# Plain float32 products on column tiles of TensorE in place of split weights, in a hybrid attention and SwiGLU block

## The chip, the cores and the metric

The kernel runs on all 8 cores of one Trainium2 chip, every core with its own copy of the program and no exchange between them. The metric is the device time of the slowest core, in microseconds. Three runs of the kernel before gave 972.9, 972.4 and 968.0 us, a median of 972.4.

## The reference

One layer of a diffusion block over 512 latent tokens and 256 context tokens, model width 2048, all in float32. Cut to what is computed:

```
mod   = silu(c)     @ w_ada + b_ada            # six rows of 2048: shift, scale, gate for each half
mod_c = silu(c_ctx) @ w_ada + b_ada
h  = rms_norm(x,   g_mix_pre) * (1 + sc1) + sh1
hc = rms_norm(ctx, g_mix_pre) * (1 + csc1) + csh1
p  = h @ w_in                                   # 2048 x 4096: keys/values 1024, queries 1536, conv 1536
pc = hc @ w_in[:, :1024]                        # context: keys and values only
oa = attention(6 query heads over 2 key heads: qk-norm, 2-D rotary, context and latent keys)
ob = attention(6 query heads over 2 key heads: rotary, window of 128, a sink logit per head)
oc = g_post * depthwise_conv3(g_pre * val)      # 512 channels
y  = concat(oa, ob, oc) @ w_out
x1 = x + gt1 * rms_norm(y, g_mix_post)
h2 = rms_norm(x1, g_ffn_pre) * (1 + sc2) + sh2
out = x1 + gt2 * rms_norm((silu(h2 @ w_gate) * (h2 @ w_up)) @ w_down, g_ffn_post)   # hidden width 5632
```

## The kernel before

Each core makes 64 of the 512 output rows. Keys and values it computes for all 768 tokens itself, the rest for its 64 tokens (66 for the convolution). So every core reads every weight once, 300 MB in all.

The weights come as "units", nearly all of 1 MiB (128 partitions x 2048 float32), in one stream that SyncE issues in program order: `STREAM` lists it, items ("w", u) for units that TensorE multiplies and ("a", n) for blocks of `w_ada` that VectorE multiplies. `rings()` gives each item the slot (a `stage` tile of 8 KB per partition) whose last item lies furthest back in the stream, among those that are alive at that point (`SLOT_LIVES`), and SyncE waits until that last item has been used. From the end of the first stage to the query stage five slots are alive, so there the item m of the stream waits until the item m-5 is used. SyncE issues in order: a load that waits holds back all behind it.

The units in order, by number: 0 to `U_KV` = 32 are the first two blocks of `w_ada` (shift and scale of the first half), then 4 units of `w_in` for keys and values of group B (to `U_A`), 4 for group A (to `U_Q`), 16 for queries (to `U_C`), 16 for the convolution (to `U_O`), 16 of `w_out` (to `U_G`), 88 of `w_gate` and `w_up` (to `U_D`) and those of `w_down`. I call the stage from `U_KV` to `U_Q` the KV stage.

The kernel before multiplies in the type fp32r, one pass of TensorE, and keeps float32's precision by splitting: ScalarE copies each unit rounded to fp32r (`split_hi`, `whi`), VectorE subtracts (`split_lo`, `wlo`), and TensorE multiplies by both. The tokens are split as well: their two parts lie side by side as 2 x 64 columns of the weights register of TensorE (`two`, later folded into one by a product with `fold`), or are multiplied apart (`three`). A slot is free once `lo_ready` says that VectorE has read it. The four other blocks of `w_ada` never reach TensorE as units: VectorE adds them up, scaled by the entries of silu(c), into `acc` (`ada_steps`), 64 steps, and TensorE sums `acc` over the partitions.

In the KV stage VectorE takes the stream's items in the stream's own order: after the split of a unit come the `ADA_STEPS` of that unit, and the loads stand in the stream in the same places. ScalarE meanwhile makes the modulated tokens h chunk by chunk (lines 697 and 699) and rounds them, VectorE subtracts (line 1061).

Gate and up units hold two chunks of 512 columns of both matrices, so a partition's row of such a load is 2 KB; those of `w_ada`, `w_out` and `w_down` are 8 KB but for the last chunks, those of queries and convolution 6 KB.

Of the kernel before, what the change touches and what calls it, by code (L numbers as in the profile page):

```python
# [40 lines left out]
U_G = U_O + KC  # L55
GROUPS = FFN // BANK
U_D = U_G + GROUPS * 8
BANKS = D // BANK


def projection(chunks, pieces):


    units = [(k, 1, 0, D) for k in range(chunks - 4)]
    for bank in range(BANKS):
        k = chunks - 4
        for n in pieces[bank]:
            units.append((k, n, BANK * bank, BANK))
            k += n
    return units  # L70


OUT = projection(KC, ((4,), (4,), (4,), (4,)))
DOWN = projection(FFN // P, ((2, 2), (2, 2), (1, 1, 1, 1), (1, 1, 1, 1)))


O_PLAIN = (3,)
D_PLAIN = (2, 3)
Y_ORDER = (0, 1, 3, 2)
assert len(OUT) == KC  # L80
U_END = U_D + len(DOWN)

O_LAST = [U_O + max(n for n, unit in enumerate(OUT) if unit[2] == BANK * b and unit[3] == BANK) for b in range(BANKS)]
D_LAST = [U_D + max(n for n, unit in enumerate(DOWN) if unit[2] == BANK * b and unit[3] == BANK) for b in range(BANKS)]
QCOLS = QC

# [28 lines left out]
ADA_Q = (0, 1, 0, 0, 0, 0, 0, 0, 0, 0, 0, 0, 0, 0, 0, 0)  # L120
# [7 lines left out]
U_ATT = U_C + 8
U_COLS = U_A + 1
K_COLS = 1
ACT_EDGE = 1
K_SLOT = 2
K_SLOT2 = 11
K_SLOT3 = 6
K_GATE = 1
PE_KEYS = (13, 5)  # L140
PE_Q = 5
ACT_KSQ, ACT_KROOT, ACT_KNORM = 3, 5, 6
ACT_KEYS = (16, 9)
DVE_KSUM, DVE_KROOT, DVE_MODS = 3, 4, 10
ACT_Z, ACT_CHI = 1, 6
DVE_CONV, DVE_CLO, DVE_GATE = 1, 12, 2


def stream():

    order, n = [("w", u) for u in range(U_KV + 1)], 0

    def ada(count):
        nonlocal n
        order.extend(("a", n + i) for i in range(count))
        n += count

    ada(sum(ADA_PRE))
    for k in range(KC):
        ada(ADA_H[k])  # L160
        order.extend(("w", u) for u in H_UNITS[k])
    for u in range(U_KV + 4, U_END):
# [11 lines left out]


def rings():


# [12 lines left out]
    split, split_before, last_split = [], [], {}
    for u in range(U_END):
        if u < U_KV:
            h = u % 3
        elif u < U_Q:
            h = u % 2
        elif u < U_G:
            h = (0, 1, 3)[(u - U_Q) % 3]
        else:
            h = (0, 1, 3, 4)[(u - U_G) % 4]  # L200
        split.append(h)
        split_before.append(last_split.get(h))
        last_split[h] = u
    return slot, fill, before, split, split_before


SLOT, FILL, BEFORE, SPLIT, SPLIT_BEFORE = rings()
# [1498 lines left out]
```

## Time and profile before

| what | value |
|---|---|
| median of 3 runs | 972.4 us (968.0 to 972.9) |
| the profiled execution, slowest core (4) | span 974.7 us |
| spans of the 8 cores | 960.9 to 974.7 us |
| TensorE matmul busy | 724.2 us, 74% |
| VectorE busy | 727.7 us, 75% |
| ScalarE busy | 534.7 us, 55% |
| queue of SyncE's loads | 296.38 MB, 93.2% of 16 DMA engines |
| moved in all | 300.40 MB, mean 308 GB/s |

The span runs from the first to the last instruction of the slowest core. Busy shares are averages over stages with different limits. "DMA share" is the mean busy share of the core's 16 DMA engines in a stretch, GB/s what they moved, PEclk the granted TensorE clock (1.00 is 2.4 GHz, 0.50 is 1.2 GHz).

### The profile page before, as it was taken

How to read it: one execution, taken by the hardware profiler on the slowest of the kernel's cores; microseconds unless marked ns; L12 is line 12 of the kernel's file. 1: busy time of each engine (PE TensorE's matmuls, PEld its weight loads, DVE VectorE, ACT ScalarE, POOL GpSimd, SP SyncE). 2: the span in 40 equal slices, each digit the busy share in tenths (PEclk: the TensorE clock that was granted, in tenths of full speed). 3: DMA queues.
4: the chain of work that ended last, by engine and by line, in shares of the span. 5: the costliest groups of instructions: out<-in, count | busy, mean ns of one | idle time of the engine just before them, and what ended most of it. 6: DMA issues, size and time to landing. Idle time of an engine off the chain costs nothing.

```text
span 974.7 us, 7816 instructions; the slowest of 8 cores (960.9 to 974.7 us)
## 1 busy us (share of the span) xinstructions
PE 724.2 (74%) x2931; PEld 505.4 (52%) x2931; DVE 727.7 (75%) x512; ACT 534.7 (55%) x459; POOL 51.8 (5%) x46
## 2 busy tenths in 40 slices
PE   2467969986986686996765867666677866898876
PEld 1345748764865443663343755454455545554443
DVE  2457979987677279675898897767776777797777
ACT  3689869401005364764435745555566656666665
POOL 2000002330000620000000000000000000000000
PEclk9879989997895697997787899999999899999999
DMA  7999999999999499899999999999999999999993
GB/s 251 330 342 343 341 295 292 320 338 326 327 332 296 155 267 325 292 313 295 326 334 296 328 318 316 315 312 311 314 311 311 317 313 328 329 343 346 338 337 106
DMA packets 86277, 300.40 MB, mean 308 GB/s; under 512 B 6772, under 2 KB 8608, under 8 KB 66208
## 3 DMA queue, kind: packets, MB, share of 16 engines
q1 hardware_dynamic: 83872, 296.38, 93.2%
q10 hardware_dynamic: 1888, 2.46, 1.1%
q0 software_dynamic: 480, 1.07, 0.5%
q8 instruction: 23, 0.38, 0.1%
q14 instruction: 14, 0.11, 0.0%
HBM read 299.36 MB, written 0.52 MB: 308 GB/s over the span
## 4 chain that ended last, share of the span: by engine, by line
DMA 48%; DVE 21%; PE 9%; SPq 9%; ACT 7%; issue 4%; POOL 1%; ACTq 1%; DVEq 0%
DMA stage<-in_w_up 16%; DMA stage<-in_w_ada 14%; DMA stage<-in_w_down 11%; DVE wlo L942 10%; SPq L565 8%; DVE acc L984 6%; ACT whi L634 5%; DMA stage<-in_w_in 3%; DMA mask<-in_mask 2%; DMA gprow<-in_g_mix_post 2%; PE PS L1306 1%; PE PS L1307 1%; PE PS L1308 1%; PE PS L1505 1%; PE PS L1595 1%
## 5 line engine op out<-in xcount | busy, mean ns | idle before, releaser
L942 DVE TENSOR_TENSOR wlo<-stage,whi 128x2048 fp32r<-128x2048 f32 (+3 forms) x228 | 488.7, 2153 | 188.5 <-ACT whi L634 188.1
L634 ACT ACTIVATE whi<-stage 128x2048 fp32r<-128x2048 f32 (+3 forms) x228 | 407.1, 1791 | 369.7 <-DMA stage<-in_w_in 110.8
L1632 PE MATMUL PS<-whi,h2s 128*128 128x512 f32 x352 | 152.9, 434 | 80.8 <-DVE wlo L942 78.4
L1633 PE MATMUL PS<-wlo,h2s 128*128 128x512 f32 x352 | 144.4, 410 | 0.0
L1632 PEld LDWEIGHTS PS<-whi,h2s 128*128 128x128 f32 x352 | 69.4, 197 | 123.8 <-DVE wlo L942 108.4
L984 DVE SCALAR_TENSOR_TENSOR acc<-stage,sil,acc 128x2048 f32<-128x2048 f32 x45 | 107.3, 2385 | 9.5 <-DMA stage<-in_w_ada 9.0
L1351 PE MATMUL PS<-whi,silp 128*128 128x512 f32 x128 | 58.8, 460 | 36.3 <-DVE wlo L942 36.2
L1633 PEld LDWEIGHTS PS<-wlo,h2s 128*128 128x128 f32 x352 | 70.1, 199 | 13.0
L1306 PE MATMUL PS<-whi,hhi 128*128 128x512 f32 x160 | 65.7, 410 | 12.9 <-DVE hlo L1061 7.9
L1307 PE MATMUL PS<-wlo,hhi 128*128 128x512 f32 x160 | 65.0, 406 | 0.0
L1308 PE MATMUL PS<-whi,hlo 128*128 128x512 f32 x160 | 64.8, 405 | 0.0
L1352 PE MATMUL PS<-wlo,silp 128*128 128x512 f32 x128 | 55.8, 436 | 0.0
L1351 PEld LDWEIGHTS PS<-whi,silp 128*128 128x128 f32 x128 | 26.7, 209 | 49.4 <-DVE wlo L942 31.1
L1312 PE MATMUL PS<-whi,hid 128*128 128x512 f32 x88 | 38.6, 439 | 18.0 <-DVE wlo L942 17.8
L1312 PE MATMUL PS<-whi,o 128*128 128x512 f32 x48 | 24.5, 510 | 25.9 <-DVE wlo L942 20.9
L1306 PEld LDWEIGHTS PS<-whi,hhi 128*128 128x128 f32 x160 | 31.9, 199 | 22.2 <-issue 7.1
L984 DVE SCALAR_TENSOR_TENSOR acc_first<-stage,sil,acc_first 128x2048 f32<-128x2048 f32 x15 | 35.3, 2350 | 5.4 <-DMA stage<-in_w_ada 4.8
L1312 PE MATMUL PS<-whi,own 128*128 128x512 f32 x48 | 26.1, 543 | 16.1 <-ACT rawA L634 9.0
L1312 PEld LDWEIGHTS PS<-whi,hid 128*128 128x128 f32 x88 | 16.5, 187 | 39.3 <-DVE wlo L942 36.2
L1308 PEld LDWEIGHTS PS<-whi,hlo 128*128 128x128 f32 x160 | 31.6, 198 | 7.0
L1307 PEld LDWEIGHTS PS<-wlo,hhi 128*128 128x128 f32 x160 | 31.7, 198 | 6.7
L1306 PE MATMUL PS<-whi,hid 128*64 128x512 f32 x88 | 34.7, 394 | 0.0
(225 smaller groups left out, 915.6 us busy)
## 6 DMA issues: line engine op xcount, KB each, us to landing
stage<-in_w_ada SPq DMA_DIRECT2D x96, 1024.0 KB, 12.6
stage<-in_w_gate SPq DMA_DIRECT2D x88, 512.0 KB, 12.2
stage<-in_w_up SPq DMA_DIRECT2D x88, 512.0 KB, 14.3
stage<-in_w_down SPq DMA_DIRECT2D x40, 1024.0 KB, 20.6
stage<-in_w_in SPq DMA_DIRECT2D x32, 768.0 KB, 11.1
stage<-in_w_out SPq DMA_DIRECT2D x16, 1024.0 KB, 9.3
stage<-in_w_in SPq DMA_DIRECT2D x8, 1024.0 KB, 11.9
xtok<-in_x SPq DMA_DIRECT2D x4, 1024.0 KB, 19.7
```

The source lines that it names most:

```text
L565: sp.dma_start(dst[:, :, w, :], src[:, 2 * i:2 * i + 2, BANK * g:BANK * g + BANK])\
L634: return nc.scalar.activation(dst, src, ACT.Copy)
L942: nc.vector.tensor_tensor(wlo[SPLIT[u]][:, 0:n], stage[SLOT["w", u]][:, 0:n], w.bitcast(F32), ALU.subtract)\
L984: nc.vector.scalar_tensor_tensor(s[:], w[:], sil[:, k:k + 1], s[:], ALU.mult, ALU.add)\
L1306: mm(dst, x_hi, w_hi, start=start, stop=False)
L1307: mm(dst, x_hi, w_lo, start=False, stop=False)
L1308: return mm(dst, x_lo, w_hi, start=False, stop=stop)
L1312: mm(dst, x, w[0], start=start, stop=False)
L1351: mm(PS[:, s, :], c4, w_hi, start=(k == 0), stop=False)
L1352: last = mm(PS[:, s, :], c4, w_lo, start=False, stop=(k == KC - 1))
L1632: mm(dst, h2s[:, k, :], w_hi, start=(k == 0), stop=False)
L1633: last = mm(dst, h2s[:, k, :], w_lo, start=False, stop=(k == KC - 1))
```

## The change

All products of up to 64 tokens are made in plain float32 straight from the slot, with no split of weights or tokens. The helper `halves` writes a product of 64 tokens into PSUM partitions 0 to 63 for the left half of the columns and 64 to 127 for the right half, that is on two column tiles of TensorE, alternately; the first stage uses four column tiles of 32, and the convolution four as well. Only the 8 units of the KV stage are still split, with `whi` and `wlo` in two pairs. Results of 64 tokens lie in memory as 128 partitions x 1024 from then on, and the norms' sums are added over the two halves by a product (`add_up`). The memory of the splits becomes slots: 10 in the first stage, 5 in the KV stage, 12 to 16 later. Gate and up are loaded chunk by chunk with rows of 2048 or 1536 columns. The gate block of the second half (`w_ada` columns from 5 D) becomes 16 units of TensorE, `U_P` to `U_G`, so `ada_steps` has 48 steps. Its loads are placed in the stream by `ADA_BEFORE`, its steps in VectorE's program by `ADA_H`, `ADA_KV` and the calls after them.

The diff, cut to the stream, the slots, the products and the waits:

```diff
-ADA_BLOCKS = (3, 4, 2, 5)
-ADA_H = (1, 0, 1, 1, 0, 1, 1, 0, 1, 1, 2, 1, 1, 1, 0, 0)
-ADA_KV = (11, 1, 5, 12)
...
+GROUPS = ((0, 2048), (2048, 2048), (4096, 1536))
+ADA_BLOCKS = (3, 4, 2)
+ADA_BEFORE = {U_KV + 1: 3, U_KV + 2: 4, U_KV + 3: 4, U_A: 4, U_A + 1: 5, U_A + 2: 5, U_A + 3: 5, U_Q: 5}
+ADA_BEFORE.update({U_Q + 2 * n + 1: 2 for n in range(6)})
+H_AT = (0, 5, 10)
+ADA_H = (1, 1, 0, 1, 0, 1, 1, 0, 1, 1, 0, 1, 1, 0, 1, 1)
+ADA_KV = (5, 5, 5, 4)
...
-SLOT_LIVES = ([(s, 0, U_END) for s in range(4)] + [(4, 0, U_KV), (5, 0, U_KV), (6, U_KV - 2, U_END), (7, U_Q + 14, U_END)] +
...
+SLOT_LIVES = ([(s, 0, U_END, None) for s in range(5)] + [(s, 0, U_KV, None) for s in range(5, 10)] +
+              [(s, U_Q + 2, U_END, "kv_used") for s in (5, 6, 7, 8, 11, 12, 13)] +
+              [(9, U_Q + 15, U_END, "ada_first_used")] +
+              [(s, U_O + 6, U_END, "attended") for s in (14, 15)] + [(10, U_P + 2, U_END, "gate_used")])
...
+                if before == "a":
                     sp.wait_ge(ada_used, n + 1)
+                elif before == "w":
+                    if U_KV <= n < U_Q:
+                        sp.wait_ge(lo_ready, n - U_KV + 1)
+                    else:
+                        sp.wait_ge(unit_used, n + 1)
...
-                    g, i = divmod(u - U_G, 8)
-                    dst = stage[s][:, :].rearrange("p (k w n) -> p k w n", k=2, w=2)
-                    for w, src in enumerate((v_gate, v_up)):
-                        sp.dma_start(dst[:, :, w, :], src[:, 2 * i:2 * i + 2, BANK * g:BANK * g + BANK])\
-                            .then_inc(stage_in[s], 16)
+                    g, k = divmod(u - U_G, KC)
+                    n, width = GROUPS[g // 2]
+                    load(to[:, 0:width], (v_gate, v_up)[g % 2][:, k, n:n + width])
...
+            def split_hi(n):
+                u = U_KV + n
+                s = SLOT["w", u]
                 act.wait_ge(stage_in[s], 16 * FILL["w", u])
+                if n >= 2:
+                    act.wait_ge(unit_used, u - 1)
+                copy_(whi[n % 2][:], stage[s][:]).then_inc(hi_ready, 1)
...
+            for n in range(4, 8):
+                split_lo(n)
+                ada_steps(ADA_KV[n - 4])
...
+            def arrived(u):
+                s = SLOT["w", u]
+                pe.wait_ge(stage_in[s], 16 * FILL["w", u])
+                return stage[s]
+
+            def halves(bank, x, w, width, start, stop):
+
+                n = width // 4
+                for b in range(2):
+                    for h in range(2):
+                        c = 2 * n * h + n * b
+                        last = mm(PS[half_rows(h), bank + b, 0:n], x, w[:, c:c + n], start=start, stop=stop)
+                return last
...
-                for s in range(4):
-                    w_hi, w_lo = w_of(u, BANK * s)
-                    mm(PS[:, s, :], c4, w_hi, start=(k == 0), stop=False)
-                    last = mm(PS[:, s, :], c4, w_lo, start=False, stop=(k == KC - 1))
+                for j in range(4):
+                    last = mm(PS[32 * j:32 * j + 32, b, :], silp[:, k, :], w[:, BANK * j:BANK * j + BANK],
+                              start=(k == 0), stop=(k == KC - 1))
...
+                for b, parts in enumerate((((0, 0), (1, 0), (0, 2), (2, 0)), ((0, 1), (1, 1), (1, 2), (2, 2)))):
+                    for j, (part, n) in enumerate(parts):
+                        rows_ = slice(32 * j, 32 * j + (2 if part == 2 else 32))
+                        last = mm(PS[rows_, C_BANK + b, :], x[part], w[:, BANK * n:BANK * n + BANK],
+                                  start=(k == 0), stop=(k == KC - 1))
...
+                halves(HID_BANK[b], h2[:, k, :], arrived(u), GROUPS[g][1], k == 0, k == KC - 1).then_inc(unit_used, 1)
```

How the loads stand in SyncE's row and how VectorE takes them, in the KV stage. `in_w_in` is a unit, `in_w_ada` a block for VectorE, `stage_51` the slot. Before, SyncE, about the second and third unit of group A:

```order
L541 DMA stage_50<-in_w_ada 128x2048 [waits ada_used]
L541 DMA stage_51<-in_w_ada 128x2048 [waits ada_used]
L541 DMA stage_52<-in_w_ada 128x2048 [waits ada_used]
L541 DMA stage_49<-in_w_ada 128x2048 [waits ada_used]
L553 DMA stage_55<-in_w_in 128x4x512 [waits ada_used]
L541 DMA stage_50<-in_w_ada 128x2048 [waits ada_used]
L553 DMA stage_51<-in_w_in 128x4x512 [waits ada_used]
L541 DMA stage_52<-in_w_ada 128x2048 [waits ada_used]
L541 DMA stage_49<-in_w_ada 128x2048 [waits ada_used]
```

Units (L553) stand between blocks (L541); these loads wait for blocks to be used (`ada_used`). VectorE, which takes the same slots:

```order
L984 SCALAR_TENSOR_TENSOR acc_first<-stage_50,sil,acc_first 128x2048 [waits ada_used,stage_in1]
L984 SCALAR_TENSOR_TENSOR acc_first<-stage_51,sil,acc_first 128x2048 [waits ada_used,stage_in2]
L984 SCALAR_TENSOR_TENSOR acc_first<-stage_52,sil,acc_first 128x2048 [waits ada_used,stage_in3]
L984 SCALAR_TENSOR_TENSOR acc_first<-stage_49,sil,acc_first 128x2048 [waits ada_used,stage_in0]
L1077 COPY rawB<-PS 128x512 [waits unit_used]
L1077 COPY rawB<-PS 128x512
L942 TENSOR_TENSOR wlo_69<-stage_55,whi_64 128x2048 [waits hi_ready]
L984 SCALAR_TENSOR_TENSOR acc_first<-stage_50,sil,acc_first 128x2048 [waits ada_used,stage_in1]
L942 TENSOR_TENSOR wlo_68<-stage_51,whi_63 128x2048 [waits hi_ready]
L984 SCALAR_TENSOR_TENSOR acc_first<-stage_52,sil,acc_first 128x2048 [waits ada_used,stage_in3]
```

VectorE takes the slots in the order in which SyncE fills them: 50, 51, 52, 49, then the unit in 55, then 50, the unit in 51, and 52. Now, SyncE at the same place:

```order
L404 DMA stage_52<-in_w_ada 128x2048 [waits ada_used]
L404 DMA stage_53<-in_w_ada 128x2048 [waits ada_used]
L404 DMA stage_49<-in_w_ada 128x2048 [waits ada_used]
L404 DMA stage_50<-in_w_ada 128x2048 [waits lo_ready]
L404 DMA stage_51<-in_w_in 128x4x512 [waits ada_used]
L404 DMA stage_52<-in_w_ada 128x2048 [waits ada_used]
L404 DMA stage_53<-in_w_ada 128x2048 [waits ada_used]
L404 DMA stage_49<-in_w_ada 128x2048 [waits ada_used]
L404 DMA stage_50<-in_w_ada 128x2048 [waits ada_used]
L404 DMA stage_51<-in_w_ada 128x2048 [waits lo_ready]
L404 DMA stage_52<-in_w_in 128x4x512 [waits ada_used]
```

Five loads now stand between one unit and the next, and the last of them waits for the split of the unit before (`lo_ready`). VectorE at that place:

```order
L781 SCALAR_TENSOR_TENSOR acc<-stage_49,sil,acc 128x2048 [waits ada_used,stage_in0]
L781 SCALAR_TENSOR_TENSOR acc<-stage_51,sil,acc 128x2048 [waits ada_used,stage_in2]
L863 COPY rawB<-PS 128x512 [waits unit_used]
L863 COPY rawB<-PS 128x512
L739 TENSOR_TENSOR wlo_68<-stage_51,whi_66 128x2048 [waits hi_ready]
L779 TENSOR_SCALAR acc_first<-stage_52,sil 128x2048 [waits unit_used,ada_used,stage_in3]
L781 SCALAR_TENSOR_TENSOR acc_first<-stage_53,sil,acc_first 128x2048 [waits ada_used,stage_in4]
L781 SCALAR_TENSOR_TENSOR acc_first<-stage_49,sil,acc_first 128x2048 [waits ada_used,stage_in0]
L781 SCALAR_TENSOR_TENSOR acc_first<-stage_50,sil,acc_first 128x2048 [waits ada_used,stage_in1]
L781 SCALAR_TENSOR_TENSOR acc_first<-stage_52,sil,acc_first 128x2048 [waits ada_used,stage_in3]
L739 TENSOR_TENSOR wlo_67<-stage_52,whi_65 128x2048 [waits hi_ready]
```

The unit in `stage_51` is loaded behind the blocks in 52, 53, 49 and 50, but VectorE takes it first and these four after it; the next unit, in 52, waits for the slot of a block that comes later still.

TensorE, in the gate and up stage, one unit and the start of the next. Before:

```order
L1632 MATMUL PS<-whi_63,h2s 128x512 [waits lo_ready,h2_lo]
L1633 MATMUL PS<-wlo_68,h2s 128x512
L1632 MATMUL PS<-whi_63,h2s 128x512
L1633 MATMUL PS<-wlo_68,h2s 128x512
L1632 MATMUL PS<-whi_63,h2s 128x512
L1633 MATMUL PS<-wlo_68,h2s 128x512
L1632 MATMUL PS<-whi_63,h2s 128x512
L1633 MATMUL PS<-wlo_68,h2s 128x512
L1632 MATMUL PS<-whi_64,h2s 128x512 [waits lo_ready]
```

Each unit opens with a wait on VectorE's split (`lo_ready`). Now, with the products into 64 partitions each:

```order
L1041 MATMUL PS<-stage_56,h_112 64x512 [waits stage_in7,h2_t]
L1041 MATMUL PS<-stage_56,h_112 64x512 x3
L1041 MATMUL PS<-stage_57,h_112 64x512 [waits stage_in8]
L1041 MATMUL PS<-stage_57,h_112 64x512 x3
```

Eight products of 128 x 512 with a wait on VectorE's split became four of 64 x 512, on two column tiles in turn, with a wait on the load itself.

## Rows read from the trace of the kernel before

**Rows 1.** The page: span, busy TensorE and VectorE, the 40 slices of DMA.
```profile
span 974.7 us, 7816 instructions; the slowest of 8 cores (960.9 to 974.7 us)
...
PE 724.2 (74%) x2931; PEld 505.4 (52%) x2931; DVE 727.7 (75%) x512; ACT 534.7 (55%) x459; POOL 51.8 (5%) x46
...
DMA  7999999999999499899999999999999999999993
GB/s 251 330 342 343 341 295 292 320 338 326 327 332 296 155 267 325 292 313 295 326 334 296 328 318 316 315 312 311 314 311 311 317 313 328 329 343 346 338 337 106
```

**Rows 2.** Windows of core 4, by stage; the columns stand in the first line.
```profile
core 4: us, PE busy (x) PEld busy (x) DVE busy (x) ACT busy (x) POOL busy (x), PEclk, DMA share, GB/s
0.00:126.00 126.00, 80.80 (x338) 58.66 (x338) 78.27 (x62) 89.33 (x65) 5.91 (x16) 0.92 0.95 321
134.00:288.00 154.00, 131.72 (x562) 106.26 (x562) 126.59 (x74) 50.95 (x61) 21.66 (x10) 0.90 0.97 319
288.00:350.00 62.00, 36.65 (x115) 28.14 (x116) 35.21 (x26) 29.57 (x35) 23.12 (x18) 0.67 0.71 233
...
0.00:323.00 323.00, 241.40 (x1000) 188.03 (x1000) 233.21 (x157) 162.22 (x156) 27.57 (x26) 0.88 0.96 318
323.00:963.00 640.00, 478.76 (x1916) 315.46 (x1916) 487.13 (x339) 369.54 (x296) 24.20 (x20) 0.92 0.96 308
```

**Rows 3.** Windows in which one row width fills the queue: 8, 8, 2, 8, 6 KB.
```profile
20.00:120.00 100.00, 72.86 (x305) 52.84 (x305) 69.04 (x52) 77.91 (x57) 0.00 (x0) 0.90 0.99 338
40.00:100.00 60.00, 42.63 (x171) 30.10 (x170) 40.25 (x32) 49.66 (x36) 0.00 (x0) 0.86 1.00 344
600.00:800.00 200.00, 144.20 (x604) 104.47 (x603) 144.84 (x82) 121.15 (x82) 0.00 (x0) 0.96 1.00 313
840.00:940.00 100.00, 87.05 (x346) 50.46 (x347) 78.71 (x43) 63.89 (x37) 0.00 (x0) 1.00 0.99 339
363.00:383.00 20.00, 11.03 (x32) 5.30 (x30) 16.70 (x18) 9.80 (x8) 0.00 (x0) 0.83 1.00 332
```

**Rows 4.** Timeline, TensorE: start, length; plain float32 scores on two column tiles.
```profile
402.71 1.08 PE L1473 MATMUL PS<-kT,qT 128*64 128x512 f32 x4
403.62 0.61 PE L1474 MATMUL PS<-kT,qT 128*64 128x256 f32 x4
404.16 0.33 PE L1494 MATMUL PS<-ident,prob 128*128 128x128 f32 x1
```

**Rows 5.** Timeline, TensorE: the same scores on the whole array, one instruction each.
```profile
394.42 1.02 PE L1473 MATMUL PS<-kT,qT 128*128 128x512 f32 x2
395.27 0.59 PE L1474 MATMUL PS<-kT,qT 128*128 128x256 f32 x2
```

**Rows 6.** Timeline, TensorE's weight loads (PEld) for the scores of rows 4.
```profile
402.71 0.20 PEld L1473 LDWEIGHTS PS<-kT,qT 128*64 128x64 f32 x4 [0.41 <-issue]
403.20 0.15 PEld L1474 LDWEIGHTS PS<-kT,qT 128*64 128x64 f32 x2 [0.28 <-issue]
```

**Rows 7.** Timeline, TensorE: products in fp32r back to back.
```profile
466.67 0.39 PE L1312 MATMUL PS<-whi,o 128*128 128x512 f32 x1
466.90 0.40 PE L1313 MATMUL PS<-wlo,o 128*128 128x512 f32 x1
```

**Rows 8.** Groups of VectorE and ScalarE between 134 and 288 us: count, busy, mean.
```profile
L984 DVE SCALAR_TENSOR_TENSOR acc_first<-stage,sil,acc_first 128x2048 f32<-128x2048 f32 x15 | 35.3, 2350 | 5.4 <-DMA stage<-in_w_ada 4.8
L942 DVE TENSOR_TENSOR wlo<-stage,whi 128x2048 fp32r<-128x2048 f32 x8 | 18.3, 2287 | 12.1 <-ACT whi L634 12.1
L1061 DVE TENSOR_TENSOR hlo<-xT,hhi 128x768 fp32r<-128x768 f32 x16 | 15.8, 999 | 3.0 <-ACT hhi L634 3.0
L634 ACT ACTIVATE whi<-stage 128x2048 fp32r<-128x2048 f32 x8 | 15.3, 1910 | 57.6 <-DMA stage<-in_w_in 57.4 <-PE PS L1313 0.2
```

**Rows 9.** Loads into slots issued from 130 to 200 us; a unit's issue and its split.
```profile
DMA to landing us min/median/max: 6.3/8.7/12.9
...
164.37 0.38 SPq L553 DMA_DIRECT2D stage<-in_w_in  x1
...
173.59 1.92 ACT L634 ACTIVATE whi<-stage 128x2048 fp32r<-128x2048 f32 x1 [0.35 <-DMA stage<-in_w_in]
```

**Rows 10.** Timeline: the end of the first stage and of the kernel.
```profile
133.54 0.39 PE L1352 MATMUL PS<-wlo,silp 128*128 128x512 f32 x1
...
140.09 0.81 ACT L697 ACTIVATE xT<-xT,modc,gain 128x512 f32<-128x512 f32 x1 [3.32 <-DVE gain L1026]
...
966.63 0.39 PE L1308 MATMUL PS<-whi,hid 128*64 128x512 f32 x1
```

More of the change, by code:

```diff
@@ L54 @@
 U_O = U_C + KC
[L55 to L85, printed above, removed]
+U_P = U_O + KC
+U_G = U_P + KC
+GROUPS = ((0, 2048), (2048, 2048), (4096, 1536))
+U_D = U_G + 2 * KC * len(GROUPS)
+U_END = U_D + FFN // P
 EDGE_TILE = 2
@@ L132 @@
[L132 to L146, printed above, removed]
-def stream():
[L151 to L162, printed above, removed]
+Q_BANK, C_BANK, Y_BANK, P_BANK, CT_BANK, SUM_BANK, GATE_BANK = 3, 0, 2, 0, 4, 4, 6
@@ new lines @@
+HID_BANK = (2, 0)
+HID_TURN = (4, 6)
+F_BANK = 2
+ADA_BLOCKS = (3, 4, 2)
+ADA_END = len(ADA_BLOCKS) * KC
+ADA_BEFORE = {U_KV + 1: 3, U_KV + 2: 4, U_KV + 3: 4, U_A: 4, U_A + 1: 5, U_A + 2: 5, U_A + 3: 5, U_Q: 5}
+ADA_BEFORE.update({U_Q + 2 * n + 1: 2 for n in range(6)})
+ADA_BEFORE[U_Q + 13] = ADA_END - sum(ADA_BEFORE.values())
+H_AT = (0, 5, 10)
+ADA_H = (1, 1, 0, 1, 0, 1, 1, 0, 1, 1, 0, 1, 1, 0, 1, 1)
+ADA_KV = (5, 5, 5, 4)
+def stream():
+    order, n = [], 0
+    for u in range(U_END):
+        for _ in range(ADA_BEFORE.get(u, 0)):
+            order.append(("a", n))
+            n += 1
@@ L181, in rings @@
     place["w", U_END] = len(STREAM)
-    lives = [[s, place["w", first] if first else -1, place["w", end], ("life", s, first)] for s, first, end in SLOT_LIVES]
+    lives = [[s, place["w", first] if first else -1, place["w", end], ("life", gate)] for s, first, end, gate in SLOT_LIVES]
     for n, item in enumerate(STREAM):
@@ L186, in rings @@
         assert free < n, item
-        kind, u = item
-        fills[s] = fills.get(s, 0) + (2 if kind == "w" and U_G <= u < U_D else 1)
+        fills[s] = fills.get(s, 0) + 1
         slot[item], fill[item], before[item] = s, fills[s], last
         life[1], life[3] = n, item
[L191 to L207, printed above, removed]
+    return slot, fill, before
+SLOT, FILL, BEFORE = rings()
 TILES = ((slice(0, 2), {0: (0, P)}), (slice(3, 5), {1: (0, P)}), (slice(2, 6, 3), {0: (0, OWN), 1: (OWN, OWN)}),
@@ L693, in _ @@
+            scale_x(0)
+            square_x(3)
+            keep_x(0)
+            square_x(4)
+            keep_x(1)
+            keep_x(2)
+            square_x(5)
+            scale_x(1)
+            for t in range(3, TT):
+                keep_x(t)
+            split_hi(0)
             act.wait_ge(mods, 6)
@@ L1296, in _ @@
+            dve.wait_ge(g_kept, 1)
+            gate(F_BANK, grow2, f_sq, f_gated)
+            rsqrt_rows(USE_F, 2)
+            dve.wait_ge(f_gated, 2)
+            for b in range(2):
+                f = slice(BANK * b, BANK * b + BANK)
+                nc.vector.scalar_tensor_tensor(x1[:, f], yg[:, f], tss[:, 2, 3:4], x1[:, f], ALU.mult, ALU.add)\
                     .then_inc(o_made, 1)
@@ L1551, in project @@
-            def project(u, unit, chunks, x_of, plain):
-                k0, count, n, cols = unit
-                for k in range(k0, k0 + count):
-                    first, end = k == 0, k == chunks - 1
-                    for c in range(0, cols, BANK):
-                        bank, w, x = (n + c) // BANK, w_of(u, cols * (k - k0) + c), x_of(k)
-                        if bank in plain:
-                            last = three(PS[0:OWN, bank, :], (x[:, 0:OWN], x[:, OWN:P]), w, first, end)
-                        else:
-                            last = two(PS[:, bank, :], x, w, first, end)
-                last.then_inc(unit_used, 1)
@@ L1563, in o_parts @@
[L1563 to L1575 removed]
+            pe.wait_ge(o_kept, len(TILES))
@@ new lines, in add_up, with turn_x1 @@
+            def add_up(n):
+                for b in range(2):
+                    last = mm(PS[:, SUM_BANK, n:n + 1], pairs[:].rearrange("p h t -> p (h t)"), tss[:, n, b:b + 1],
+                              start=(b == 0), stop=(b == 1))
+                last.then_inc(summed, 1)
+            def turn_x1():
+                pe.wait_ge(diag_made, 1)
+                for n in range(2):
+                    for i in range(4):
+                        k = 4 * n + i
+                        last = mm(PS[:, GATE_BANK + n, P * i:P * i + P], x1[:, P * k:P * k + P], diag[:], start=True, stop=True)
+                    last.then_inc(h2_turned, 1)
```

1068 lines of the change are left out of this document (401 added, 667 removed).

## Prediction

> **What bounds the kernel now.** First the page: the digits of DMA are 9 almost everywhere and 300.4 MB move at 308 GB/s, while TensorE and VectorE are busy for only three quarters of the span [rows 1]. Then the windows by stage, which tell where loads stop: their queue is full (share 0.95 to 0.97) in the first stage, in the KV stage and from 323 us to the end; the one hole is 288 to 350 us, at share 0.71 and 233 GB/s [rows 2]. Then windows in which one row width fills the queue. At the same share of 0.99 or 1.00 it moves 338, 344 and 339 GB/s with rows of 8 KB, 332 with 6 KB and 313 with the 2 KB of gate and up [rows 3]. So the kernel is bound by its loads, and a unit (1.0486 MB) comes every 3.1 us. An engine counts only where it keeps slots from coming free. The trace's span of 974.7 us lies 2.3 us above the median of 972.4; I sum against 974.7 and multiply by 0.998 at the end.
>
> **Products on column tiles.** The attention of the kernel before has such products already. Two instructions of 512 plain float32 columns, on different column tiles, take from 402.71 to 403.62 us together: 0.91 us for four passes [rows 4]. One such instruction on the whole array takes 0.85 us (394.42 to 395.27) [rows 5], so two column tiles do run at once. A unit has two such pairs: 1.8 us, against 8 x 0.23 = 1.84 us for eight fp32r products now [rows 7]. Both are below the 3.1 us of its load, so TensorE changes nothing in the stages of 64 tokens. At half the clock it would be near 3.6 us, above the 3.1; between 323 and 963 us the granted clock was 0.92 of 2.4 GHz, though [rows 2]. Four column tiles at once stand in no row. The lower bound is all four at once (0.9 us a unit in the first stage, 1.75 a unit of the convolution with its eight products), the upper is two by two (1.8 and 3.5 us). I take the lower side, being nearer to what rows 4 do with two, and keep 3.5 for a rival.
>
> The Trainium skill speaks against this: in "TensorE: Matmul & The Clock Gate", Part 3, a weight load overlaps products in flight only when its row group differs, and column tiles share all row groups. Here four weight loads of 64 columns for four products ran within the 0.91 us and the second group's loads began before the first group's products ended [rows 6], so this trace doesn't bear it out for column tiles; by the rule, each unit would pay its eight loads besides eight passes, and be TensorE-bound.
>
> **The splits that go.** Some 220 copies of 1.91 us leave ScalarE and as many subtractions of 2.29 us leave VectorE [rows 8], 420 and 500 us of work. None of it sets the end, since the queue is full beside it. Their gain is memory: more slots. The 16 steps of the fourth block of `w_ada` (2.35 us each [rows 8]) go to TensorE at 1.8 us, hidden too.
>
> **First stage.** Loads of 40.4 MB at 321 GB/s end it at 126 us [rows 2]. Before, its last product ended only at 133.5 and the first chunk of h began at 140.1 [rows 10]. Without split the last unit is multiplied at once, so h begins at 130 to 134. The next-but-one unit, w33, is the fifth load behind: 126 + 5 x 3.1 = 141.5 us, split by 145.
>
> **KV stage: the turn for the worse.** Slots stay five. In SyncE's order 3, 7, 11, 15, 20, 25 and 30 blocks precede the second to eighth unit of the stage; in VectorE's order only 1, 4, 7, 11, 16, 21 and 26 do. VectorE stops for a unit while four slots hold landed blocks that stand behind that unit in its program. So nothing loads from the unit's landing until its split is done and the next steps free slots. Rounds, from split to split:
> - split: ScalarE's copy 1.9 and the subtraction 2.3, 4.2 us [rows 8];
> - the loads after it: 3.1 each but the last, whose time from issue to landing is 6.3 us at the shortest (median 8.7) [rows 9]. One unit of w_in issued at 164.37 was copied at 173.59, 9.2 us [rows 9];
> - ahead of them VectorE's steps that free the slots: 2.35 each, plus the subtraction of a chunk of h at 1.0 [rows 8].
>
> For the three rounds of group B the slot that matters comes after two, three and four steps with h (3.35 each, and 0.9 of small work): 7.6, 10.9, 14.3, each plus 3.1 + 6.3 and 4.2: 21.3, 24.6 and 28.0 us. The next three rounds have one step and six loads: 2.35 + 5 x 3.1 + 6.3 + 4.2 = 28.4 us each. From 145: 145 + 73.9 + 85.2 = 304 us for the last split; TensorE's 72 products of it at 0.23 us [rows 7] make 321 us, against 288 before. Some 79 items have landed by then, 83 to 84 MB with the rest, against 318 GB/s x 323 us = 102.7 MB before [rows 2]. The kernel is 19 MB, or 57 us, behind. ScalarE, slack before (57.6 us of its idle time are waits for loads [rows 8]), doesn't shorten this.
>
> **After it.** Rings of 12 to 16 slots hold 40 us of loads. That covers the chain over k-norm, queries and attention which made the hole of 288 to 350 us [rows 2], and no VectorE split holds a slot. I count the queue full from 321: 300.4 - 83.5 = 216.9 MB. At 338 GB/s, 642 us; about 50 MB of it at the 332 of 6 KB rows adds 3, small loads 1: last landing 967 us. Here the wide rows earn: the 92 MB of gate and up take 273 us at 338 instead of 295 at 313 [rows 3]. A bound on the good side is 344 GB/s for all (631 us), on the bad side 332 (653 us).
>
> The Trainium skill ("DMA: Bandwidth & Descriptors", Specifications) puts the shortest transfer at line rate at 512 B or more, by which 2 KB rows would lose nothing. Rows 3 disagree, 313 against 338 at the same share; by the rule those 22 us would not be gained.
>
> **The end.** From the last product's start at 966.63 to the end at 974.7 there are 8 us [rows 1, 10]; plus a unit of 1.8: 967 + 1.8 + 7.7 = 976.5. Times 0.998: **974 us**. Losses of some 35 us in the KV stage and 19 MB, gains of 22 us of row width, 24 us of the hole, 7 at the first stage: nearly level.
>
> **Rivals.**
> 1. *TensorE becomes the bound* (slower). If column tiles don't overlap under load, a MiB costs 8 x 0.43 = 3.4 us, above 3.1, the point from which it decides. 176 MiB follow U_Q: 605 us, with 110 of convolution and 40 of attention: 321 + 755 + 8 = 1084. At half clock for a whole stage: up to +70. Against it: rows 4 and 5, and the clock of 0.92 to 1.00 in long stages.
> 2. *Four column tiles run two by two* (slower). The convolution then costs 16 x 1.75 = 28 us more of TensorE, just when the rings are used up by k-norm and attention. It decides once TensorE is over 40 us behind the loads; of 28 I count 15 to 24 uncovered: 989 to 998.
> 3. *The rounds are shorter and the queue faster* (faster). If loads into an empty queue land 3 us sooner than I count, six rounds give 18 us; 344 GB/s for the rest gives 11: 945 to 960. For it: 344 held for 60 us [rows 3]. Against: 6.3 was the shortest of all landings.
> 4. *The mismatch of orders costs nothing* (faster), because SyncE's loads get ahead as before. Then 974 - 57 = 917. Against: each waits for a slot that VectorE hasn't freed.
> 5. *Row width isn't what gives 313* (slower): something in the stage does, and 2 KB to 8 KB changes nothing: 974 + 22 = 996.
>
> **Chances.** Level as forecast 0.62, with its own range of 956 to 992; rival 1 0.06, rival 2 0.09, rival 3 0.14, rival 4 0.05, rival 5 0.04. A measurement can tell about 0.5% from no change, so faster is under 967.5 and slower over 977.3. Within the level case I put 0.12 faster, 0.28 same, 0.22 slower: the rounds are built of shortest landings, so errors there go rather up. In all, faster 0.12 + 0.14 + 0.05 = 0.31, same 0.28, slower 0.22 + 0.06 + 0.09 + 0.04 = 0.41. The range is 948 to 1000; below lies rival 4 with the edge of rival 3, above rival 1 with the tail of the level case, 0.2 in all.
>
> **What the changed profile would show.** DMA digits of 6 or 7 from 140 to 305 us, some 220 GB/s there, with VectorE's idle time put down to `whi` or `in_w_in`; a last split near 304 us; if those digits are 9, the KV step is wrong. From 321 us on digits of 9, no hole, and 338 GB/s in gate and up, where 313 would mean rival 5. Gate and up units of four products in 1.8 us; 3.4 and a TensorE share near 1.00 would mean rival 1. Units of the convolution of 1.75 us, or 3.5 for rival 2. I am wrong altogether if the loads pause after 350 us for more than 10 us, or if the KV stage ends before 295 us.

## The result and the profile after

The changed kernel took 998.0 us (989.6 to 998.6 in four runs) against 972.7 for the kernel before: a ratio of 1.0247, with a 95% interval of 1.0203 to 1.0292. It is slower, where I forecast 974 and "nearly level"; the range of 948 to 1000 holds the time, by 2 us. Ratios here and below compare executions in which no die ran clearly longer than the other at a lower granted clock; "VectorE's order altered" below has one such execution (its three others took 943 to 944 us), and so no interval. The page of the profiled execution (its two rows of 40 slices hold against those of [rows 1]):

```profile
span 995.8 us, 6909 instructions; the slowest of 8 cores (969.1 to 995.8 us)
...
PE 664.3 (67%) x2969; PEld 287.5 (29%) x2969; DVE 206.7 (21%) x218; ACT 129.0 (13%) x185; POOL 55.0 (6%) x47
...
DMA  7999996567666989999999999999999999999993
GB/s 248 339 338 341 331 308 169 169 211 250 205 200 198 302 261 338 331 337 339 298 317 334 341 340 336 341 343 337 340 342 335 338 341 329 342 342 331 343 341 142
```

VectorE went from 727.7 to 206.7 us of work and ScalarE from 534.7 to 129.0, and the kernel got slower. The digits of DMA tell where: seven slices, 150 to 320 us, stand at 5 to 7. Behind them the rates are above those of before, 340 where 313 stood. The slowest core's windows (core 7; columns as in rows 2):

```profile
0.00:126.00 126.00, 65.64 (x350) 19.62 (x350) 11.69 (x30) 33.82 (x36) 6.11 (x16) 0.83 0.95 319
134.00:322.00 188.00, 146.19 (x507) 117.81 (x508) 100.83 (x57) 46.85 (x58) 15.82 (x9) 0.72 0.67 207
322.00:500.00 178.00, 129.27 (x696) 58.60 (x696) 69.35 (x88) 32.09 (x64) 33.13 (x22) 0.74 0.97 315
500.00:980.00 480.00, 312.69 (x1380) 88.60 (x1376) 19.06 (x30) 11.70 (x20) 0.00 (x0) 1.00 0.99 337
```

The KV stage moves 207 GB/s at a share of 0.67, where before it was 319 at 0.97 [rows 2]. From 500 us on the queue is full at 337. The same queue from 134 to 320 us, in slices of 4.65 us, core 7:

```profile
DMA  9981999308993039894059997069998029999109
GB/s 329 329 311 30 245 258 251 137 9 247 277 257 118 0 122 289 270 292 155 4 201 273 314 289 277 0 211 257 275 312 303 0 67 291 303 314 318 60 14 268
```

Each unit leaves a slice at or near zero. One round on the engines (timelines of VectorE, of SyncE's issues and of ScalarE, core 7; start, length):

```profile
252.03 2.29 DVE L739 TENSOR_TENSOR wlo<-stage,whi 128x2048 fp32r<-128x2048 f32 x1 [13.79 <-ACT whi L510]
254.24 1.28 DVE L779 TENSOR_SCALAR acc_first<-stage,sil 128x2048 f32<-128x2048 f32 x1
255.63 9.72 DVE L781 SCALAR_TENSOR_TENSOR acc_first<-stage,sil,acc_first 128x2048 f32<-128x2048 f32 x4
280.55 2.29 DVE L739 TENSOR_TENSOR wlo<-stage,whi 128x2048 fp32r<-128x2048 f32 x1 [15.20 <-ACT whi L510]
```

```profile
255.55 8.51 SPq L404 DMA_DIRECT2D stage<-in_w_ada  x5
265.37 0.38 SPq L404 DMA_DIRECT2D stage<-in_w_in  x1
```

```profile
278.60 1.91 ACT L510 ACTIVATE whi<-stage 128x2048 fp32r<-128x2048 f32 x1 [26.12 <-DMA stage<-in_w_in]
```

VectorE takes its five blocks in 11 us, frees a slot with each, then stands idle for 15.2 us until ScalarE has copied the next unit, which itself waited for the load issued at 265.37. That load is the sixth in the queue and lands 13 us later; behind it SyncE issues nothing, since the next slot belongs to a block behind the unit in VectorE's program. That the bracket names ScalarE, not a DMA, is the last link only: ScalarE's own row says what it waited for.

### The profile page after: what moved, and what is told of

It reads as the page before. It is cut to its first block, busy times and chain, and to the rows that moved or that the text cites. A ratio compares the mean times of both kernels' runs of the same rounds, so it can differ in the third digit from the quotient of the medians.

```text
span 995.8 us, 6909 instructions; the slowest of 8 cores (969.1 to 995.8 us)
## 1 busy us (share of the span) xinstructions
PE 664.3 (67%) x2969; PEld 287.5 (29%) x2969; DVE 206.7 (21%) x218; ACT 129.0 (13%) x185; POOL 55.0 (6%) x47
## 4 chain that ended last, share of the span: by engine, by line
DMA 74%; PE 10%; DVE 9%; ACT 2%; issue 2%; SPq 1%; ACTq 1%; DVEq 0%
DMA stage<-in_w_ada 18%; DMA stage<-in_w_up 15%; DMA stage<-in_w_down 13%; DMA stage<-in_w_gate 13%; DMA stage<-in_w_in 12%; DVE acc L781 4%; DMA stage<-in_w_out 3%; PE PS L1041 3%; DVE acc_first L781 2%; PE PS L1138 2%; ACT whi L510 1%; ACTq L597 1%; SPq L404 1%; PE PS L1215 1%; DVE wlo L739 1%
## 5 line engine op out<-in xcount | busy, mean ns | idle before, releaser
L1041 PE MATMUL PS<-stage,h 128*64 128x512 f32 (+1 forms) x768 | 173.7, 574 | 94.6 <-DMA stage<-in_w_gate 48.7
L1041 PE MATMUL PS<-stage,hid 128*64 128x512 f32 x352 | 85.2, 605 | 49.8 <-DMA stage<-in_w_down 49.8
L1041 PEld LDWEIGHTS PS<-stage,h 128*64 128x64 f32 x768 | 47.5, 137 | 218.2 <-DMA stage<-in_w_gate 79.4
L1021 PE MATMUL PS<-whi,hhi 128*128 128x512 f32 x160 | 76.5, 478 | 44.5 <-DVE wlo L739 23.6
L1071 PE MATMUL PS<-stage,silp 128*32 128x512 f32 x256 | 51.9, 896 | 54.9 <-DMA stage<-in_w_ada 54.9
L781 DVE SCALAR_TENSOR_TENSOR acc<-stage,sil,acc 128x2048 f32<-128x2048 f32 x30 | 73.4, 2448 | 35.4 <-DMA stage<-in_w_ada 34.5
L1041 PE MATMUL PS<-stage,own 128*64 128x384 f32 x128 | 39.4, 764 | 45.8 <-DMA stage<-in_w_in 45.8
L1021 PEld LDWEIGHTS PS<-whi,hhi 128*128 128x128 f32 x160 | 38.2, 239 | 56.6 <-DVE wlo L739 25.2
L1041 PEld LDWEIGHTS PS<-stage,hid 128*64 128x64 f32 x352 | 21.5, 136 | 112.6 <-DMA stage<-in_w_down 82.2
L1041 PE MATMUL PS<-stage,silb 128*64 128x512 f32 x128 | 31.0, 605 | 16.7 <-DMA stage<-in_w_ada 16.6
L1041 PE MATMUL PS<-stage,oT 128*64 128x512 f32 x128 | 30.8, 621 | 7.6 <-DMA stage<-in_w_out 7.6
L1138 PE MATMUL PS<-stage,own 128*32 128x512 f32 (+1 forms) x256 | 33.4, 654 | 0.6 <-DMA stage<-in_w_in 0.4
## 6 DMA issues: line engine op xcount, KB each, us to landing
stage<-in_w_in SPq DMA_DIRECT2D x32, 768.0 KB, 26.6
stage<-in_w_gate SPq DMA_DIRECT2D x16, 768.0 KB, 29.4
```

The costliest lines, as they stand in the source:

```text
L781: nc.vector.scalar_tensor_tensor(s[:], w[:], sil[:, k:k + 1], s[:], ALU.mult, ALU.add)\
L1021: mm(dst, x_hi, w_hi, start=start, stop=False)
L1041: last = mm(PS[half_rows(h), bank + b, 0:n], x, w[:, c:c + n], start=start, stop=stop)
L1071: last = mm(PS[32 * j:32 * j + 32, b, :], silp[:, k, :], w[:, BANK * j:BANK * j + BANK], start=(k == 0), stop=(k == KC - 1))
L1138: last = mm(PS[rows_, C_BANK + b, :], x[part], w[:, BANK * n:BANK * n + BANK], start=(k == 0), stop=(k == KC - 1))
```

## Experiments

The "lead" of a unit is the number of blocks that SyncE loads ahead of it and VectorE takes only behind it; in the changed kernel it is 2, 3 and then 4. "Aligned" below is the changed kernel with one line of numbers altered, so that every lead is 0. Ratios are to the kernel before, run on the same chip.

**1. Which order, or what else, starves the queue?** Four kernels. The aligned one:

```diff
-ADA_BEFORE = {U_KV + 1: 3, U_KV + 2: 4, U_KV + 3: 4, U_A: 4, U_A + 1: 5, U_A + 2: 5, U_A + 3: 5, U_Q: 5}
+ADA_BEFORE = {U_KV + 1: 1, U_KV + 2: 3, U_KV + 3: 3, U_A: 4, U_A + 1: 5, U_A + 2: 5, U_A + 3: 5, U_Q: 6}
```

> The changed kernel with its loads of w_ada in the KV stage placed where VectorE takes them (1, 4, 7, 11, 16, 21 and 26 blocks ahead of the units instead of 3, 7, 11, 15, 20, 25 and 30); nothing else is changed, and the bytes are the same. Theory (the mismatch of the two orders starves the queue): the stage from 134 to 320 us, now 207 GB/s, goes back to about 320, the last split to 265-285 us, and the time falls by 55 to 70 us, to 930-943, below the kernel before. Rival (TensorE's lower clock in the stage, or VectorE's own work there, is what stretches it): the last split stays near 310 us and the time within 10 us of 998.

Measured: 931.7 us (930.7 to 940.9), ratio 0.957 (0.952 to 0.963). The windows of its core 0:

```profile
134.00:268.00 134.00, 126.67 (x546) 102.06 (x546) 108.37 (x60) 48.20 (x61) 22.08 (x9) 0.96 0.99 321
...
500.00:700.00 200.00, 129.29 (x540) 34.25 (x536) 4.90 (x4) 4.10 (x4) 0.00 (x0) 0.99 0.99 339
```

and VectorE's wait ahead of a split there:

```profile
242.27 2.29 DVE L739 TENSOR_TENSOR wlo<-stage,whi 128x2048 fp32r<-128x2048 f32 x1 [3.46 <-ACT whi L510]
```

The stage's 321 GB/s are back, the last split starts at 242 us in place of 310 (earlier than I expected), and VectorE waits 3.5 us for a split where it waited 15.2. The granted clock rose with it, from 0.72 to 0.96. Since only numbers of the stream were changed, the low clock isn't what starved the queue.

The other order altered instead:

```diff
-ADA_H = (1, 1, 0, 1, 0, 1, 1, 0, 1, 1, 0, 1, 1, 0, 1, 1)
-ADA_KV = (5, 5, 5, 4)
+ADA_H = (3, 1, 1, 0, 1, 1, 1, 1, 1, 1, 0, 1, 1, 1, 1, 0)
+ADA_KV = (5, 5, 5, 5)
```

> The same mismatch removed from the other side: SyncE's order stays as in the changed kernel, VectorE takes 3, 7, 11, 15, 20, 25 and 30 blocks ahead of its units' splits (ADA_H and ADA_KV). Theory: as in the first, 930-945 us; the KV stage ends up to 9 us later than there, since more steps stand ahead of the splits, and later rings hide that. If it is the place of the loads in the stream that matters and not the agreement of the orders: near 998.

Measured: 929.0 us in the one execution that can be compared (span 927.0), without an interval; it agrees with the 931.7 of aligned. So neither place of the loads is better by itself, as far as one execution tells: what counts is that both orders agree.

A lead of two blocks at every unit (`ADA_BEFORE` of 3, 3, 3, 4, 5, 5, 5 and 6):

> The lead of the loads over VectorE's order cut to two blocks at each unit (after: 2, 3, 4, 4, 4, 4, 4). Theory: while VectorE waits for a unit, three of five slots can still load, so the idle stretch of the queue shrinks but doesn't vanish: about halfway, 955-975 us, DMA 260-290 GB/s in the stage. If the agreement has to be exact (any lead costs the whole round): near 998. If two slots of slack cover it all: 930-943.

Measured: 960.6 us, ratio 0.985 (0.982 to 0.988), between the two; its core 0 moves 252 GB/s from 134 to 290 us at a share of 0.76. The loss grows with the lead: leads of 0, of 2 and of up to 4 give ratios of 0.957, 0.985 and 1.025.

And the kernel before, with a lead put in after its stream is built:

```diff
     assert n == ADA_END, n
+    for u, lead in zip(range(U_Q - 1, U_KV, -1), (4, 3, 4, 3, 4, 3, 2)):
+        at = order.index(("w", u))
+        while lead and order[at + 1][0] == "a":
+            order[at], order[at + 1] = order[at + 1], order[at]
+            at += 1
+            lead -= 1
```

> The kernel BEFORE, its split products and its slots untouched, with such a lead put into its stream: the units of the KV stage stand 2, 3, 4, 3, 4, 3 and 4 blocks later among the loads than in VectorE's program. Theory: the same starvation in another kernel, 50 to 60 us slower than before, 1020-1035. Rival (the loss belongs to something else the change does in that stage, slots or plain products): 970-980.

Measured: 1036.6 us, ratio 1.062 (1.058 to 1.067): 61 us lost, a little more than I expected. Its KV stage (window of core 5):

```profile
134.00:340.00 206.00, 136.03 (x553) 108.56 (x553) 115.56 (x70) 51.07 (x61) 13.40 (x10) 0.80 0.66 215
```

The share of 0.66 is that of the changed kernel (0.67), with none of its other edits. The four together show the cause: undone from either side (from VectorE's in one execution), halved, and brought about alone elsewhere.

**2. Row width.** Gate and up of the aligned kernel in rows of 2 and 1.5 KB (the values then stand in other places, and the output is not the reference's):

```diff
-                    load(to[:, 0:width], (v_gate, v_up)[g % 2][:, k, n:n + width])
+                    q, c = divmod(k, 4)
+                    part = width // 4
+                    load(to[:, 0:width].rearrange("p (k n) -> p k n", k=4),
+                         (v_gate, v_up)[g % 2][:, 4 * q:4 * q + 4, n + part * c:n + part * c + part])
```

> The aligned kernel (931.7 us) with gate and up loaded as blocks of four chunks by a quarter of the columns, so rows of 2 KB and 1.5 KB instead of 8 and 6; each byte is still loaded once, TensorE multiplies the same number of columns, but the values stand in other places, so the output isn't the reference's. Theory (the row width sets the rate): gate and up at 310 to 315 GB/s at a full share instead of 338, +20 to +26 us, 952 to 958. Rival (another thing in that stage of the kernel before, its splits or its two DMA calls a unit, gave 313): 338 GB/s and 928 to 935.

Measured: 962.8 us, ratio 0.982 (0.978 to 0.987), against 0.957 and 0.959 in two series of aligned on other chips: 2.4 to 2.5%, some 24 us. Its slower core 3, in gate and up and then in the 8-KB rows of down:

```profile
540.00:700.00 160.00, 95.54 (x400) 25.89 (x400) 2.45 (x2) 4.09 (x4) 0.00 (x0) 0.99 0.99 312
840.00:900.00 60.00, 36.80 (x154) 9.21 (x152) 0.00 (x0) 0.00 (x0) 0.00 (x0) 1.00 1.00 337
```

312 GB/s at a share of 0.99, with VectorE idle beside it: it is the rows, not the splits. (That the time is 963, above the 952 to 958 expected, is mostly the chip's: the kernel before took 980.9 us there, not 975.1, and 0.982 of 975.1 is 958.)

**3. Column tiles.** The changed kernel with the loops over `h` and `b` in `halves` swapped.

> The changed kernel with the products of a unit in the other order: both of the left column tile, then both of the right (in halves, the loops h and b swapped). Theory (column tiles work at once, products on one tile one after the other): a unit of gate or up takes 2.6 to 3.4 us of TensorE instead of 1.94, still at or under the 3.1 of its load unless 3.4, so the time is 998 to 1010. Rival (the tiles don't matter for the time of a product, the rows of 1.94 come from elsewhere): 1.94 us again.

Measured: 997.2 us in one run. First a unit of the changed kernel, then two units of this one:

```profile
700.56 1.94 PE L1041 MATMUL PS<-stage,h 128*64 128x512 f32 x8 [1.54 <-DMA stage<-in_w_gate]
```

```profile
700.31 5.38 PE L1041 MATMUL PS<-stage,h 128*64 128x512 f32 x16 [1.97 <-DMA stage<-in_w_gate]
```

2.69 us a unit in place of 1.94: two products on one tile follow one another, on two tiles they run together. (It isn't the 3.4 us of four products one after the other, 4 x 0.85 by [rows 5], as in this order too some neighbours stand on different tiles.) The time doesn't rise, as far as one run tells; the load of a unit takes 3.1 us.

**4. The hole behind the KV stage.** On core 7 the queue moves 152 and 109 GB/s from 345 to 355 us. ScalarE and VectorE of the changed kernel there:

```profile
337.37 4.44 ACTq L597 DMA_DIRECT2D sinQ<-in_rope_sin  x1
...
343.62 0.54 ACTq L597 DMA_DIRECT2D mask<-in_mask  x1
344.25 1.48 ACT L616 ACTIVATE ks<-rawA 128x1536 f32<-128x1536 f32 x1 [9.58 <-issue]
...
345.77 1.75 DVE L871 TENSOR_REDUCE kss<-ks 128x12 f32<-128x1536 f32 x1 [8.14 <-ACT ks L616]
...
348.94 7.55 DVE L781 SCALAR_TENSOR_TENSOR acc<-stage,sil,acc 128x2048 f32<-128x2048 f32 x3
```

ScalarE issues the tables' loads for 11 us before it squares the keys, and VectorE's next slot-freeing step comes at 349. I moved the squares and the root (L616 and the `sqrt_` behind it) ahead of the issues, in the changed kernel and in aligned, and ran both kernels again on the same chip.

> The changed kernel, but ScalarE squares the keys and takes the root of their sums before it issues the eight loads of the tables (rope, gains, mask) instead of behind them. On the slowest core of the changed kernel these issues stand from 333.1 to 343.6 us, VectorE's sum of the squares waits for them, and its next steps, which free slots, wait behind it; the queue runs at 40 to 50% between 345 and 355 us. Theory (this stall is the part of the miss behind the KV stage): 4 to 8 us faster than the changed kernel on the same chip. Rival (the hole is the loads of the tables themselves, with their short rows, or the loss is given back later): within 2 us of it.

> The changed kernel once more, to be compared on the same chip: 2.0 to 2.9% slower than before.

> Both edits: the aligned stream, and the squares ahead of the tables' issues. In the aligned kernel the same dip is shorter (181 to 253 GB/s for 20 us on core 0, none on core 2). Theory: 0 to 4 us faster than aligned alone. Rival: the rotary step of GpSimd now waits longer for its tables, and queries and attention move back, 0 to 3 us slower.

> The aligned kernel once more on this chip: 0.952 to 0.963 of the kernel before.

| kernel | us | ratio (95%) |
|---|---|---|
| changed, squares first | 1003.1 | 1.022 (1.018 to 1.025) |
| changed | 1003.7 | 1.022 (1.017 to 1.028) |
| aligned, squares first | 954.5 | 0.972 (0.968 to 0.976) |
| aligned | 937.3 | 0.959 (0.952 to 0.965) |

My theory fell: nothing gained in the one, 17 us (1.3% by the ratios) lost in the other. The traces (timelines, and for the last row a window) show where part of it goes: GpSimd's rotary step waits for the last table. In the changed kernel (core 7), then in aligned with the squares first (core 3):

```profile
343.62 0.54 ACTq L597 DMA_DIRECT2D mask<-in_mask  x1
...
349.68 7.80 POOL L363 TENSOR_TENSOR ks<-rawB,sinK 128x192 f32<-128x192 f32 x4 [136.24 <-DMA mask<-in_mask]
```

```profile
298.76 0.65 ACTq L609 DMA_DIRECT2D mask<-in_mask  x1
...
340.39 4.26 POOL L363 TENSOR_TENSOR ks<-rawB,sinK 128x192 f32<-128x192 f32 x4 [142.00 <-DMA mask<-in_mask]
```

```profile
345.00:360.00 15.00, 7.18 (x30) 4.05 (x32) 5.23 (x2) 1.30 (x2) 14.76 (x11) 0.55 0.15 65
```

From issue to use it is 6 us in the one and 41 in the other, where SyncE's loads had got into the queues first. In aligned itself it is 11 us on this core and 15 to 22 us on cores 0, 3 and 7 of the first series; in the changed kernel with the squares first 22 us (core 7). On core 3 of the last kernel queries and attention move back, the ring runs dry, and from 345 to 360 us 65 GB/s are left. From 250 to 360 us this core moves 244 GB/s, against 276 on core 3 of aligned: 3.5 MB, or 10 us. How the 17 us of the medians divide between this and the hole shown next wasn't measured. The stall of the issues seems to let small loads through before the large ones; it is not free to remove.

In aligned itself a hole is left at the end of the KV stage, on some cores. The slowest but one of the second series (core 3) moves nothing from 275 to 285 us:

```profile
270.00:275.00 5.00, 5.00 (x20) 4.15 (x20) 0.00 (x0) 0.00 (x0) 0.00 (x0) 0.81 0.39 157
275.00:280.00 5.00, 5.00 (x20) 4.15 (x20) 0.00 (x0) 0.00 (x0) 0.00 (x0) 0.81 0.00 0
280.00:285.00 5.00, 5.00 (x20) 3.94 (x19) 0.00 (x0) 0.00 (x0) 0.00 (x0) 0.81 0.00 0
```

TensorE, at a granted clock of 0.81, is the late one: SyncE waits 25.7 us until TensorE has used the first query unit (`unit_used`), which TensorE takes behind the last key product, and VectorE has no block left. The hole goes with that clock: from 250 to 270 us cores 2 and 3 have 0.81 and then move 122 and 68 GB/s (270 to 290 us); the six others have 1.00 and move 233 to 329. I gave VectorE three more blocks there (`U_Q: 9`, and `ada_steps(5)` in place of 2):

> The aligned kernel with three more blocks of w_ada ahead of the first query unit in the stream, and VectorE taking them before it waits for the last key product (5 steps in place of 2). Theory: VectorE frees slots in the 10 us in which it now waits at the end of the KV stage, so the dip of 10 to 20 us near 275 us gets smaller: 1 to 4 us faster than aligned, 928 to 931. Rival (the dip is set by the copies of the keys that free slots of the ring, not by VectorE's steps): 931 to 933. If VectorE then comes late to the copies and the norm: up to 8 us slower.

Measured: 941.1 us, ratio 0.959 (0.956 to 0.962). Its slowest core (core 2, again at 0.81) moves 309 GB/s from 270 to 290 us, so the hole is filled there, but the ratio is that of aligned. A likely reason is that the median of aligned hardly holds the hole: in its second series the profiled execution, the one with the hole, took 950.0 us and the three others 936.7 to 937.7. That those three lack the hole isn't shown, and on its own chip this kernel had no aligned one beside it. The spans of the cores are closer to each other (927 to 940, in aligned's second series 926 to 948).

**5. A dip at a full share.** In every trace looked at, that of before too, the queue moves about 250 GB/s for 14 to 25 us behind attention (252 from 485 to 500 us on core 7 of the changed kernel). There ScalarE and GpSimd load rows of biases and gains spread over 64 partitions. In aligned I let them read 64 distinct rows of another matrix, as many bytes (the output is then not the reference's):

> The aligned kernel; the eight loads that spread one row of a bias or gain over 64 partitions, once attention is done, read 64 distinct rows of w_out instead (as many bytes, in the same rows of 4 KB, at the same places of the program; their values are other ones, so the output isn't the reference's). In the aligned kernel the queue moves about 245 GB/s at a full share for some 15 to 25 us there. Theory (64 reads of the same row are what is slow): 320 GB/s or more there and 3 to 7 us faster than aligned, 0.950 to 0.955 of the kernel before. Rival (the 4-KB rows, or that two more queues take part): the dip stays and the time is the aligned one, 0.957 to 0.959.

Measured: 946.5 us, ratio 0.968 (0.964 to 0.972), with the dip unchanged: slices of 3.5 us at 225, 250, 248, 276 and 254 GB/s, all digits 9. So it isn't that the same row is read again. Nor is it the 4-KB rows alone: in the kernel before these loads have rows of 8 KB, and its core 4 has the dip too, with 236, 241, 220 and 239 GB/s in slices of 3.5 us from 442 us, then 421 and 379. That two more queues load beside SyncE's, or that these loads fill only 64 partitions each, remain; neither was tried. Part of a dip is made up right behind it (on core 7 of the changed kernel 410 GB/s from 510 to 515 us). The time of this run is above aligned's for the reason just shown: its cores 0 to 3 have the clock of 0.81 from 250 to 270 us and then the hole, and had moved 91 to 92 MB by 300 us, cores 5 to 7 94 to 96.

## Why the prediction was right or wrong

**KV stage.** Right in mechanism, and nearly in size. Forecast rounds of 21.3, 24.6, 28.0 and three of 28.4 us; between the splits of core 7 lie 23.0, 25.2, 28.4, 29.4, 28.5 and 29.1, of core 4 (the core of the rows before) 23.6, 25.6, 26.6, 27.4, 27.0 and 27.2. The first of them starts from a split that ended at 148.4 us (core 7), forecast 145. The last split ended at 312.0 on core 7, 305.2 on core 4, forecast 304.

The inside of a round was divided wrongly, in two ways that nearly cancel. Forecast were 5 x 3.1 = 15.5 us for the loads ahead and the shortest landing, 6.3 us, for the unit: 21.8. In the round shown above the six issues span only 9.8 us (255.55 to 265.37), and the unit's load took 13.2 us to its copy: 23.0. No unit had 6.3 us: from issue to copy lie 10.0 to 13.2 us on core 7 and 7.9 to 10.7 on core 1. The forecast also made no difference between cores, and the metric asks for the slowest. That step is worth 5 us (81.7 MB moved by 322 us, forecast 83.5).

The products behind the last split were forecast at 0.23 us each, to end at 321 us. On core 7 they took 0.26 us most of the time, 20.6 us in all at a mean granted clock of 0.76, and ended at 332.6.

**The queue is full from 321.** This step failed. It moved 315 GB/s from 322 to 500 us: 56.1 MB in 178 us, that at 336 would take 167. Of the 11 us the hole of experiment 4 is some 6 and the dip of experiment 5 some 4 (252 against 336 in 15 us). Of the hole of before I had said that rings of 12 to 16 slots cover it; but SyncE was still filling the ring when the chain over the keys' norm began, and so little was covered. (Its "24 us" doesn't follow from [rows 2] either: 62 us at 233 GB/s against 338 are 19 us. The sum to 974 doesn't use it.) "Small loads 1 us" was the term for the dip.

**Wide rows.** Right: 337 to 339 GB/s, and 24 us when undone. On the rule of the Trainium skill ("DMA: Bandwidth & Descriptors", Specifications) that 512 B reach line rate, the runs decide against it for this stream: 2 KB gives 312.

**Column tiles.** Right: 1.94 us against the 1.8 forecast, and rival 1 is out. The Trainium skill's rule on weight loads ("TensorE: Matmul & The Clock Gate", Part 3) isn't borne out here: eight loads and eight passes fit in 1.94 us, though column tiles share their row group. Four tiles at once also work: 1.06 us a unit in the first stage at a clock of 0.96, 1.94 where it was 0.50, both of core 7:

```profile
43.60 1.06 PE L1071 MATMUL PS<-stage,silp 128*32 128x512 f32 x8 [1.50 <-DMA stage<-in_w_ada]
...
99.91 1.93 PE L1071 MATMUL PS<-stage,silp 128*32 128x512 f32 x8 [0.82 <-DMA stage<-in_w_ada]
...
441.19 2.30 PE L1138 MATMUL PS<-stage,own 128*32 128x512 f32 x16
```

The convolution's unit takes 2.30 us at a granted clock of 0.81 (440 to 447 us) and 1.92 at 1.00 (from 461.33 us on), a little above the 1.75 that I took and well below rival 2's 3.5. Rival 2 named the very time that was measured (989 to 998), by a mechanism that isn't there.

**First stage.** Right: h begins at 132.8 us (130 to 134).

**The end.** From the last unit's start (985.30) to the end 10.5 us, forecast 9.5.

Together 5.4 + 11 + 2.4 (1.4 for 337 GB/s instead of 338 from 500 us on, 1.0 for the end) make 19 us, the way from 976.5 to 995.8. I called the sum level since each gain was set against the one large loss; two of the gains had a term left out, both of them in the 180 us behind the loss. The level case's own range ended at 992, so the measured 998 lies outside the case that I had put first; that the whole range still holds it is in part luck. Slower had the largest of the three chances, 0.41, though the text said "nearly level".

**And the change as a whole.** The parts that it was made of are worth 43 us (aligned, 0.957), of which the rows are 24; the other 19 weren't taken apart by a run. A mismatch of two tables took 66 us back.

## What to carry over

Where one engine issues loads in a fixed order into a ring and another frees the slots in its own, compare the two orders item by item before anything else: with five slots, leads of two to four items cost 66 us over seven units, some 9 us at each, whatever the engines' shares say. A DMA row of full digits broken by zeros at even distances is how it looks. And where a chain shortly behind a starved stage is "covered by the ring", check that the ring is full by then.

## What the hardware showed that I had not expected

A load of 160 KB, issued on another engine's queue, was used 6 us after its issue when SyncE's own loads were few, and 41 us after it when they had filled the queues. And identical programs differ by core: 969 to 996 us in the changed kernel, 921 to 929 in aligned's first series. Each round of the starved stage waits out one landing, so a core with later landings loses in every round: from 140 to 310 us the median from issue to landing is 5.7 us on core 1 and 7.8 on core 7. Core 1's last split started at 293.8, core 7's at 309.7; in aligned the eight lie within 5 us.
